# A gated recurrence on eight cores: chunk inflows scaled in place in PSUM, and another order of its steps

### What is the reference?

```python
SEQ, D_MODEL, DEPTH = 2048, 1024, 2        # HG: 4 heads of 128, both directions
def gates(z, lb_d):
    f = lb_d + (1.0 - lb_d) * jax.nn.sigmoid(z)
    k = (1.0 - lb_d) * jax.nn.sigmoid(-z)
    return heads(k), heads(jnp.log(f))
...
b = jnp.cumsum(g, axis=3)
q_in = q * jnp.exp(b)
k_in = k * jnp.exp(-b)
scores = jnp.where(mask, jnp.einsum('bhncd,bhnsd->bhncs', q_in, k_in), 0.0)
o_intra = jnp.einsum('bhncs,bhnsv->bhncv', scores, v)
d_state = jnp.einsum('bhncd,bhncv->bhndv', k * jnp.exp(b_last - b), v)
decay = jnp.exp(b_last[:, :, :, 0, :])
def step(S, inp):
    ds_n, dec_n, q_n = inp
    o_n = jnp.einsum('bhcd,bhdv->bhcv', q_n, S)
    return dec_n[..., None] * S + ds_n, o_n
```

### What was edited?

VectorE multiplies the whole inflow bank in PSUM by a broadcast column, in place, in one instruction; `carry` then reads PSUM. In layer 0 ScalarE still scales the even units, chunk by chunk, in place. The inflows alternate between banks 0 and 5, and all gates use bank 1. The decays go to GpSimd, with a copy of the middle scale (`mid`). The log decays have three buffers instead of two. The order of the steps changes on PE, ScalarE and VectorE; on ScalarE the passes of the gate now alternate with the other work.

```diff
+        G_BANK = (0, 5)
+        def act_scales(layer, u):
+            return layer == 0 and u % 2 == 0
...
             def gate(u):
-                if u >= 2:
-                    e.wait_ge(*ev("hE", layer, u - 2))
+                if u >= 1:
+                    e.wait_ge(*ev("hE", layer, u - 1))
...
-                proj(e, PS[u % 2], wslot(wi, d * KC * 256, 256), blk, (hd % 2) * 128).then_inc(
+                proj(e, PS[1], wslot(wi, d * KC * 256, 256), blk, (hd % 2) * 128).then_inc(
...
             def inflow(u):                     # PE
                 e.wait_ge(*ev("hKTs", layer, u))
-                if u >= 1:
-                    e.wait_ge(*ev("hGW", layer, u - 1))
+                if u >= 2:
+                    e.wait_ge(*ev("hX", layer, u - 2))
...
             for s in range(NU + 3):            # PE
+                if s + 2 < NU:
+                    gate(s + 2)
                 if second(s - 3):
                     output(s - 3)
-                if s + 2 < NU:
-                    gate(s + 2)
                 if 1 <= s <= NU:
                     turn(s - 1)
-                    intra(s - 1)
+                    inflow(s - 1)
                 if second(s - 3):
                     squares(s - 3)
                 if 1 <= s <= NU:
-                    inflow(s - 1)
+                    intra(s - 1)
...
             def inflow(u):                     # ScalarE
-                    if u >= 1 and not (n == 3 and ends(u - 1)):
-                        e.wait_ge(*ev("hS", layer, u - 1, n))
-                    e.activation(out=GW[:, cs], in_=PS[5][:, cs], func=AF.Copy, scale=w_).then_inc(
-                        *tick("act_hg", ("hG", layer, u, n), ("hGW", layer, u)))
+                    e.activation(out=bank[:, cs], in_=bank[:, cs], func=AF.Copy, scale=w_).then_inc(
+                        *tick("act_hg", ("hG", layer, u)))
...
             for s in range(NU + 4):            # ScalarE
-                if 1 <= s <= NU:
-                    scales(s - 1)
-                if 2 <= s <= NU + 1:
-                    inflow(s - 2)
-                if s + 1 < NU:
-                    decay(s + 1)
-                if second(s - 4):
-                    rstds(s - 4)
+                now, new, end = 1 <= s <= NU, s + 1 < NU, second(s - 4)
+                if new:
+                    gate(s + 1, 0)
+                if now:
+                    scales(s - 1, 0)
+                if new:
+                    gate(s + 1, 1)
+                if now:
+                    scales(s - 1, 1)
+                if 2 <= s <= NU + 1 and act_scales(layer, s - 2):
+                    inflow(s - 2)
+                if new:
+                    gate(s + 1, 2)
+                if end:
+                    rstds(s - 4, 0)
+                if new:
+                    gate(s + 1, 3)
                 if second(s - 3):
                     squares(s - 3)
-                if 1 <= s <= NU:
+                if end:
+                    rstds(s - 4, 1)
+                if now:
                     keys(s - 1)
...
+            def inflow(u):                     # VectorE
+                w_ = P_[:, :, 0:1] if d else N_[:, :, 128:129]
+                g_ = PS[G_BANK[u % 2]][:].rearrange("p (n d) -> p n d", n=4)
+                e.wait_ge(*ev("phG", layer, u))
+                e.tensor_tensor(out=g_, in0=g_, in1=mk_ap(w_, 0, [[130, 4], [0, 128]]), op=ALU.mult).then_inc(
+                    *tick("dve_hg", ("hG", layer, u)))
...
             for s in range(NU + 4):            # VectorE
-                if old:
-                    mask(s - 2)
                 if now:
                     key(s - 1)
-                if old:
-                    carry(s - 2, 0)
+                if new:
+                    scan(s, 1)
                 if now:
                     query(s - 1)
-                if old:
-                    carry(s - 2, 1)
-                if new:
-                    scan(s, 1)
-                if old:
-                    carry(s - 2, 2)
+                if old and not act_scales(layer, s - 2):
+                    inflow(s - 2)
                 if new:
                     scan(s, 0)
                 if old:
-                    carry(s - 2, 3)
-                if now:
-                    decays(s - 1)
+                    carry(s - 2, 0)
+                    mask(s - 2)
+                    carry(s - 2, 1)
                 if second(s - 4):
                     mix(s - 4)
+                if old:
+                    carry(s - 2, 2)
+                    carry(s - 2, 3)
...
+            def decays(u):                     # GpSimd
+                e.wait_ge(*ev("hPN", layer, u, 1))
+                if u >= 2:
+                    e.wait_ge(*ev("hX", layer, u - 2))
+                    e.wait_ge(*ev("hZ", layer, u - 2))
+                e.tensor_copy(out=mid[u % 2].unsqueeze(2), in_=N_[:, :, 128:129] if UNITS[u][1] else P_[:, :, 0:1])
+                e.tensor_tensor(out=dec[u % 2].unsqueeze(2), in0=P_[:, :, 0:1], in1=N_[:, :, 128:129],
+                                op=ALU.mult).then_inc(*tick("pool_hg", ("hdec", layer, u)))
...
             for s in range(NU + 4):            # GpSimd
+                if 1 <= s <= NU:
+                    decays(s - 1)
+                if second(s - 4):
+                    gates(s - 4)
                 if 2 <= s <= NU + 1:
                     states(s - 2)
-                if second(s - 4):
-                    gates(s - 4)
```

More of the change, by code:

```diff
@@ L191, in emit_program @@
         VTbd = VTbd_flat.rearrange("p (r k) -> p r k", r=32)
-        EH = [scrf(i * 2048, 512) for i in range(2)]
+        EH = [scrf(off, 512) for off in (0, 2048, 21632)]
         CE = scrf(4096, 512)
@@ L199, in emit_program @@
         Sin = [scrf(17536 + i * 2048, 512).rearrange("p (n d) -> p n d", n=4) for i in range(2)]
-        GW = scrf(21632, 512)
         dec = [scrf(23680 + i * 16, 4) for i in range(2)]
+        mid = [scrf(23712 + i * 16, 4) for i in range(2)]
         qin1 = [scrb(24192 + b * 1024, 512) for b in range(4)]
@@ L486, in gate @@
                 e.wait_ge(*ev("wload", wi))
-                if u >= 2:
-                    e.wait_ge(*ev("hE", layer, u - 2))
-                else:
-                    e.wait_ge(*ev("sev", layer, 44 + u))
-                proj(e, PS[u % 2], wslot(wi, d * KC * 256, 256), blk, (hd % 2) * 128).then_inc(
+                if u >= 1:
+                    e.wait_ge(*ev("hE", layer, u - 1))
+                else:
+                    e.wait_ge(*ev("sev", layer, 45))
+                proj(e, PS[1], wslot(wi, d * KC * 256, 256), blk, (hd % 2) * 128).then_inc(
                     *tick("pe_hg", ("phF", layer, u), ("wfree", wi)))
@@ L525, in inflow @@
                 e.wait_ge(*ev("hKTs", layer, u))
-                if u >= 1:
-                    e.wait_ge(*ev("hGW", layer, u - 1))
-                else:
-                    e.wait_ge(*ev("ca2", layer, 3, 1))
+                if u >= 2:
+                    e.wait_ge(*ev("hX", layer, u - 2))
+                elif u == 1:
+                    e.wait_ge(*ev("ca2", layer, 3, 1))
+                else:
+                    e.wait_ge(*ev("sev", layer, 44))
+                bank = PS[G_BANK[u % 2]]
                 for c in range(4):
                     cs = slice(c * 128, (c + 1) * 128)
-                    last = e.matmul(PS[5][:, cs], KTs[u % 2][:, cs], vtm[:, blk * 4 + c, hd * 128:(hd + 1) * 128],
+                    last = e.matmul(bank[:, cs], KTs[u % 2][:, cs], vtm[:, blk * 4 + c, hd * 128:(hd + 1) * 128],
                                     start=True, stop=True)
@@ L830, in act_hg, with gate @@
         def act_hg(e, layer):
-            def decay(u):
+            def gate(u, part):
                 hd, d, blk, two = UNITS[u]
[L833 to L856, removed]
@@ L858, in scales @@
-            def scales(u):
-                src = mk_ap(CE, 0, [[HB, 4], [256, 2], [1, HB]])
[L860 to L870, removed]
+                H_ = EH[u % 3]
@@ new lines, in gate @@
+                if part == 0:
+                    e.wait_ge(*ev("phF", layer, u))
+                    if u >= 3:
+                        e.wait_ge(*ev("hC", layer, u - 3))
+                    else:
+                        e.wait_ge(*ev("ctap", layer, 3, 1))
+                    src = PS[1][:].rearrange("p (n a t) -> p n a t", n=4, a=2)
+                    e.activation(out=mk_ap(H_, 0, [[HB, 4], [256, 2], [1, HB]]), in_=src, func=AF.Exp,
+                                 scale=-1.0).then_inc(*tick("act_hg", ("hE", layer, u)))
+                elif part == 1:
+                    e.wait_ge(*ev("hE", layer, u))
+                    e.activation(out=H_, in_=H_, func=AF.Ln, bias=1.0).then_inc(
+                        *tick("act_hg", ("hL" if layer == 0 else "hL0", layer, u)))
+                elif part == 2 and layer > 0:
+                    e.wait_ge(*ev("hL0", layer, u))
```

(74 more changed lines are left out.)

### What does the profiler show before the change?

One profiled execution on the slowest core, in us unless ns is written; L12 is line 12 of the kernel. 1 busy time (PEld: TensorE's weight loads), 2 busy tenths in 40 slices (PEclk: granted clock), 3 DMA queues, 4 the chain that ended last, 5 costly groups with the idle time before them and its releaser, 6 DMA issues.

```text
span 2205.8 us, 30027 instructions; the slowest of 8 cores (2182.9 to 2205.8 us)
## 1 busy us (share of the span) xinstructions
PE 1954.1 (89%) x9730; PEld 950.1 (43%) x9916; DVE 878.8 (40%) x1520; ACT 835.9 (38%) x1668; POOL 250.4 (11%) x246
## 2 busy tenths in 40 slices
PE   5799878768899999999999987776879999999996
PEld 3344444434444444444444434443434444444444
DVE  5311499835562111311141148883556211122212
ACT  5113777735531100411121389993653211023202
POOL 0000023310001110111000002322000011010100
PEclk8899988779999999999999998877989999999998
DMA  7501202041035555667530210204012667556761
GB/s 203 96 1 27 32 2 30 1 114 20 1 39 77 77 73 71 88 104 90 70 79 1 38 20 1 30 1 114 1 20 27 80 77 91 72 78 94 111 90 77
DMA packets 180455, 127.87 MB, mean 58 GB/s; under 512 B 3408, under 2 KB 167504, under 8 KB 180304
## 3 DMA queue, kind: packets, MB, share of 16 engines
q0 software_dynamic: 165952, 89.14, 31.4%
q1 hardware_dynamic: 14352, 36.80, 5.3%
HBM read 198.28 MB, written 16.78 MB: 97 GB/s over the span
## 4 chain that ended last, share of the span: by engine, by line
PE 72%; ACT 9%; issue 6%; DVE 6%; DMA 5%; POOL 2%; ACTq 0%; DVEq 0%; SPq 0%; another core or an unknown queue 0%; POOLq 0%
PE ps L299 38%; PE ps L648 14%; PE ps L376 5%; PE ps L597 5%; DVE BIG L1193 2%; DMA WB<-w_gate_up 2%; ACT BIG L889 2%; PE ps L406 2%; PE ps L464 1%; DMA WB<-w_in 1%; ACT BIG L869 1%; PE ps L465 1%; PE ps L449 1%; PE ps L313 1%; ACT BIG L839 1%
## 5 line engine op out<-in xcount | busy, mean ns | idle before, releaser
L299 PE MATMUL ps<-hT,WB 128*128 128x512 bf16 x4373 | 1012.0, 389 | 58.0 <-POOL BIG L1364 22.3
L299 PEld LDWEIGHTS ps<-hT,WB 128*128 128x128 bf16 x4480 | 444.2, 100 | 593.4 <-issue 101.8
L928 ACT ACTIVATE BIG<-ps 128x512 f32<-128x512 f32 x176 | 104.4, 597 | 621.3 <-PE ps L299 621.3
L648 PE MATMUL ps<-BIG,WB 128*128 128x512 bf16 x1380 | 303.1, 379 | 6.0 <-DVE BIG L1255 3.1
L1255 DVE TENSOR_TENSOR BIG<-BIG,ps 128x512 bf16<-128x512 f32 x176 | 121.0, 687 | 461.2 <-PE ps L299 457.1
L648 PEld LDWEIGHTS ps<-BIG,WB 128*128 128x128 bf16 x1408 | 137.4, 98 | 171.6 <-issue 6.4
L1300 POOL DMA_DIRECT2D WB<-w_gate_up x88 | 76.9, 878 | 731.8 <-PE ps L299 457.3
L1271 DVE TENSOR_TENSOR xT<-xT,ps 128x512 f32<-128x512 f32 x64 | 44.0, 688 | 265.0 <-PE ps L648 265.0
L597 PE MATMUL ps<-BIG,WB 128*128 128x512 bf16 x500 | 114.5, 387 | 5.9 <-DVE BIG L1087 5.3
L685 ACT ACTIVATE BIG<-xT 128x512 bf16<-128x512 f32 x128 | 74.6, 623 | 113.0 <-DVE xT L1271 69.7
L376 PE MATMUL ps<-BIG 128*128 128x512 bf16 x488 | 108.1, 378 | 0.4
(11 more groups left out here) (119 smaller groups left out, 1805.9 us busy)
## 6 DMA issues: line engine op xcount, KB each, us to landing
WB<-w_gate_up POOLq DMA_DIRECT2D x88, 512.0 KB, 7.7
WB<-w_down POOLq DMA_DIRECT2D x16, 1408.0 KB, 11.5
WB<-w_in POOLq DMA_DIRECT2D x18, 512.0 KB, 7.5
BIG<-x SPq DMA_DIRECT2D x16, 512.0 KB, 6.4
spill<-xT SPq DMA_DIRECT2D x8, 1024.0 KB, 12.7
xT<-spill SPq DMA_DIRECT2D x8, 1024.0 KB, 16.3
out<-BIG SPq DMA_DIRECT2D x16, 512.0 KB, 2.8
WB<-w_in POOLq DMA_DIRECT2D x6, 1024.0 KB, 8.7
```

The source lines that it names most:

```text
L299: last = e.matmul(bank[0:n, :], wap[:, kc, c0:c0 + n], hT[:, kc, blkslice(blk)], start=kc == 0, stop=kc == KC - 1)
L648: last = e.matmul(bank[:], dap[:, j, f2 * 128:(f2 + 1) * 128], actT[:, j, b2 * 512:(b2 + 1) * 512], start=j == 0, stop=j == NJ - 1)
L928: e.activation(out=SIL[gi % 2], in_=PS[(gi % 2) * 2][:], func=AF.Silu).then_inc(*tick("act_ffn", ("fsil", layer, gi)))
```

### How fast was the old version?

| what | value |
|---|---|
| time, median of 3 runs | 2204.31 us (2201.94 to 2475.51) |
| the profiled execution's own time | 2207.3 us |
| its span on the slowest core | 2205.8 us |
| PE busy in the span | 1954.1 us (89%) |
| VectorE (DVE) busy | 878.8 us (40%) |
| ScalarE (ACT) busy | 835.9 us (38%) |
| GpSimd (POOL) busy | 250.4 us (11%) |

### Did it help?

New time over old: 1.0245, so slower.

The changed kernel takes 2256.9 us (median of 3 runs, 2254.41 to 2260.07) against 2204.31 us before: 1.0245 times the time before, 95% interval 1.0212 to 1.0278. The forecast was 2178 us. Runs in which the cores of one die ran at a lower clock are left out of every ratio here (so 1.0245 is not the quotient of the two medians); where too few others remained for an interval, the single times are given.

The account below looks back on a forecast made before the run. VectorE was taken to bound layer 0 and ScalarE layer 1, with VectorE bounding both after the change. Savings of 18 us (layer 1), 5 to 6 (layer 0) and 2 (carries) made 26 us: 2178 us, range 2150 to 2202.

Parts of the forecast that it names:

- The bound: Recurrence: VectorE becomes the bound in layer 1 too; at 93% busy, 5.62 us a unit in layer 0, 5.64 in layer 1.
- The loads themselves: Recurrence, work a unit: VectorE 5.22 us in layer 0 and 5.24 in layer 1; ScalarE about 4.7 in layer 1.
- The strongest way to slower: PE's inflow, right behind the transposes, waits for ScalarE's key copy: 6.3 us a unit, 2224 us; chance 0.06 (over 2% slower).
- Its term for PE: Recurrence, both layers: PE's work of 4.54 us a unit, beside about 0.9 us of wait, with the clock at 0.83.
- The in-place scaling of a bank by VectorE: Inflow scaling in the recurrence: one VectorE pass over a PSUM bank costs 0.68 us, judged by the mask's pass.
- The single gate bank: PE's gate in the recurrence: counted within the slower case of 6.3 us a unit, with no size of its own.
- The stall of the carries beside GpSimd: VectorE's carries, median 0.345, up to 1.07 us beside GpSimd's state multiply: stall moves to another VectorE instruction; only 2 us gained.
- the decays that VectorE gave away: Recurrence: moving the decays to GpSimd takes 0.50 us a unit off VectorE.
- The gain that did not come: Recurrence: 18 us saved in layer 1, 5 to 6 us in layer 0, 2 us for the carries; 26 us in sum.

### Why was the prediction wrong?

The main cause of the loss is the new order of the steps, not the work that was moved. The orders of PE and VectorE alone, made in the kernel from before the change, cost 2.58% (2.32 to 2.85); the whole change costs 2.45% (2.12 to 2.78). The change with only PE's order and the place of the mask put back is 0.45% (0.29 to 0.61) slower than before. The new order makes two rings, rounds of engines that wait for each other from one unit to the next.

- **The bound.** The prediction took the two fullest engines as the bound: a unit of the recurrence would cost VectorE's work divided by the 93% that VectorE had reached, 5.6 us in either layer. This step failed. The loads themselves came out near the sums: VectorE was busy 127.78 of 170 us in layer 0, which times a period of 6.77 us is 5.09 us a unit (5.22 was forecast), and 109.14 of 140 us in layer 1, which times 6.83 is 5.32 us (5.24 was forecast); ScalarE fell to 92.76/140 x 6.83 = 4.53 us in layer 1 (4.7 was forecast). But the period rose to 6.77 and 6.83 us, and VectorE reached 75% and 78% where the sum needed 93%. The share that it had reached under the old order did not hold under the new one; the diff reorders PE, ScalarE and VectorE, and swaps two steps on GpSimd.
- **The first ring.** In the old order PE did the products inside a chunk (intra) between transposing the keys and using their copy, and so hid ScalarE's copy. In the new order the inflow matmuls stand right behind the transposes, and PE waits about 1 us in nearly every unit: its idle time there between 260 and 440 us went from 4.9 to 33.6 us. In layer 1 the old order hid the copy badly already: there the idle time went from 26.8 to 40.1 us. With PE's order alone put back the kernel was 1.4% slower than before (2236.9 and 2240.4 us against 2207.0), and the wait was gone.
- **The second ring, which the prediction did not see.** The mask, by which VectorE takes the scores out of PSUM, went from the head of VectorE's step to behind five long instructions and a carry. Intra waits for the mask of the unit before, because the scores have one PSUM bank, and the next key waits for intra, because there is one key buffer. With PE's order put back, 31.6 us between 260 and 440 us passed in waits of intra for the mask, and a unit took 6.22 us. With the mask alone put back the kernel was 1.08% slower than before (0.70 to 1.46); in layer 1 seven of its eight cores were then back at 186.3 to 193.3 us (192.1 before), and the eighth, at a lower clock, took 211.6. Either order alone undone leaves the other ring; only both together bring it to 0.45%.
- **The strongest way to slower was named, but far too cheap.** The prediction described PE's wait for the key copy and gave it 6.3 us a unit, 2224 us and a chance of 0.06. Its term for PE, 4.54 us a unit, was taken at the clock of before, 0.83. At 0.79 and 0.73 in the changed kernel the same products kept PE busy for 130.54/170 x 6.77 = 5.20 us a unit in layer 0 and 109.99/140 x 6.83 = 5.37 us in layer 1. Between 1404 and 1424 us PE ran at a granted clock of 0.50: there the gate took 3.60 us where it takes 1.89 at full clock, and PE's chain of transposes, wait, inflow, intra and gate gave 6.84 us a unit. The gate's matmuls between 260 and 440 us cost 74.0 us, 61.7 before.
- **What it priced rightly, and one price that was off.** The in-place scaling of a bank by VectorE cost 0.69 us (0.68 forecast). The single gate bank hardly matters: PE waited 4.0 us in either layer for the bank to be read. The stall of the carries beside GpSimd moved to another VectorE instruction, as forecast: the longest carry fell from 1075 to 350 ns now that it reads PSUM, and the key, which reads two SBUF tensors, rose from a mean of 690 to about 900 ns, up to 1.50 us: the 26 of 64 keys that ran mostly beside GpSimd's state multiply took 1.16 us in the mean, the others 0.72. The price that was off held that stall unseen: the decays that VectorE gave away were counted at their mean of 0.50 us, but 38 of the 64 had taken 0.15 us, and only the 26 beside a GpSimd multiply 1.01.
- **The Trainium skill beside that row.** The page "SBUF — State Buffer", section "Who interferes with whom", says that a VectorE instruction with two SBUF inputs contends with a GpSimd instruction that reads SBUF, and one with at most one SBUF input outside the two-port modes does not. By that rule the stall leaves a carry that reads one input from PSUM and falls on the next instruction with two SBUF inputs; the trace agrees, 1075 to 350 ns on the one and 690 to 900 ns on the other.
- **The gain that did not come.** With both orders put back, ScalarE is relieved and VectorE is at 85% and 83%, but a unit still takes 5.89 and 6.23 us, where the old kernel took 5.79 and 6.20. PE then waits 15.5 us in layer 0 for GpSimd's state multiply, and GpSimd's busy share there is 45% (76.37 of 170 us) where it was 31%; its two tiny decay instructions take 0.47 and 0.57 us each. PE also waits 12.8 us there for the query, which VectorE now makes behind a scan. The new order of ScalarE and GpSimd also stood in that run. That any of these sets the period was not tried and stays open. Putting the decays on VectorE is no proof against it, since that lengthened the second ring (3.13% slower than the kernel before) while both rings were still in place.

### What carries over to other kernels?

When a diff changes the order of an engine's program, write down, engine by engine, what stands between the producer of a buffer and its reader, and close every ring (who waits for whom until the next unit of the same step) before summing loads. Long work placed between handing data to another engine and reading back its answer hides that answer for nothing; taken out, the whole round trip lands on the ring. Undo a reordering in pairs as well as singly: with two rings near one period, each undone alone looks like half a cause.

### What did the hardware show that was not expected?

PE's clock took part in the loss, and a high load did not raise it at once. In the changed kernel, 1404.4 to 1424.4 us, PE was busy 18.0 of 20 us and the granted clock was 0.50, the 1.2 GHz level. Cores of one execution differ by it: in the changed kernel the carries of layer 1 took 199.5 us on core 3, at a mean granted clock of 0.80, and 220.1 us on core 5, at 0.65, where all cores of the kernel before took 192 to 193 us.

With the mask alone put back, core 0 sat at 0.50 in the window 1380 to 1400 us with PE busy 17.05 us, and core 3, on the same program, at 1.00 with PE busy 14.59 us. Core 0 had run at full clock before; its inflow (543), gate (307) and transposes (528) as the clock fell, at about 1332 us:

```profile
1321.75 0.38 PE L543 MATMUL ps<-xT,BIG 128*128 128x128 bf16 x4 [0.93 <-ACT BIG L888]
...
1326.20 0.38 PE L543 MATMUL ps<-xT,BIG 128*128 128x128 bf16 x4 [0.98 <-ACT BIG L888]
...
1327.56 1.90 PE L307 MATMUL ps<-hT,WB 128*128 128x512 bf16 x8
1330.36 0.38 PE L528 MATMUL ps<-kb_sb,BIG 128*128 128x128 bf16 x4 [0.89 <-ACT BIG L868]
1331.72 0.53 PE L543 MATMUL ps<-xT,BIG 128*128 128x128 bf16 x4 [0.98 <-ACT BIG L888]
...
1333.50 3.60 PE L307 MATMUL ps<-hT,WB 128*128 128x512 bf16 x8
```

The last two waits before the fall were 0.89 and 0.98 us. From inflow to inflow PE's chain, with nothing but the wait for the copy in it, takes 4.45 us at full clock (1321.75 to 1326.20) and 6.84 us at half clock. So the level of the clock is worth 2.4 us a unit to this chain, more than the wait of 0.98 us itself. At half clock the chain is its own bound; at full clock other waits come in, as the 0.70 us for the key in the 5.31 us of core 3, and between the two cores the level was worth 1.5 us a unit.

The Trainium skill, page "TensorE: Matmul & The Clock Gate", section "A second HAM failure mode: psum-queue depth-cycling", describes short idle times of PE between groups of matmuls that make its clock swing between the two levels. The trace agrees that the clock swings under such waits, since core 0 went from 1.00 to 0.50 with waits of under 1 us. But the waits do not tell the levels apart: core 3 held 1.00 from 1380 to 1400 us with waits of 0.70 to 1.77 us, while core 0 held 0.50 with waits of 0.98 us alone. What decides between them was not found.
